# Two expert tables joined row by row and fetched by one gather per expert

## The diff under test

The host lays the two tables side by side, so that an expert has one row of 2,048 floats (8 KB): first `u`, then `v`. One gather fetches it into a pair buffer; both halves are used in the same step, and the lag of ten steps is gone. There are four pair buffers in the place of the eight rows, and two more in `kv1` once the attention of block B1 is over; three of them are in use until the mixer M00 is over. Gelu is applied step by step, VectorE makes each diagonal from the identity, gelu's result and the gate, and all 512 `v` rows go through TensorE.

```diff
-        arena = sb("arena", 1024 * ROWS)
+        arena = sb("arena", 4 * PAIR)
...
+        def pair(i):
+            return arena[:, PAIR * i:PAIR * i + PAIR] if i < 4 else kv1[:, PAIR * (i - 4):PAIR * (i - 3)]
...
             def down(n):        # TensorE
-                if on_vector(n):
-                    return
-                w.wait_ge(sig.sem("row%d" % i), landed_at["down", n])
                 w.wait_ge(*at("diag", n))
                 for h in range(2):
-                    ins = pe.matmul(bank(b), diags(n % 4), arow(i)[:, 512 * h:512 * h + 512], start=(k == 0), stop=(k == 127))
+                    ins = pe.matmul(bank(b), diags(n % 4), pair(slot_of[n])[:, 1024 + 512 * h:1536 + 512 * h], start=(k == 0), stop=(k == 127))
...
             def gelu(n):        # ScalarE
-                if k % G != G - 1:
-                    return
-                act.activation(wexp[:, c:c + G], hid[:, c:c + G], ACT.Gelu_apprx_tanh).then_inc(*up("gelu", n // G))
+                act.activation(wexp[:, c:c + 1], hid[:, c:c + 1], ACT.Gelu_apprx_tanh).then_inc(*up("gelu", n))
-            def weigh(n):
-                act.activation(diags(n % 4), ident, ACT.Copy, scale=wexp[:, c:c + 1]).then_inc(*up("diag", n))
...
             def down(n):        # VectorE
-                    v.scalar_tensor_tensor(x3[:, t, :], arow(i), wexp[:, c:c + 1], x3[:, t, :], ALU.mult,
-                                           ALU.add).then_inc(*up("accumulate", n))
+                w.wait_ge(*at("gelu", n))
+                w.wait_ge(*at("gated", l, t, k // 32))
+                if n >= 4:
+                    w.wait_ge(*at("down_mm", n - 4))
+                v.tensor_scalar(diags(n % 4), ident, wexp[:, c:c + 1], gate[t][:, k:k + 1], ALU.mult, ALU.mult).then_inc(*up("diag", n))
...
-            for kind, n, i in gathers:
+            for n, i in gathers:
-                pool.indirect_dma_start(arow(i), None, tab,
-                                        bass.IndirectOffsetOnAxis(ap=eidx[:, 128 * t + k:128 * t + k + 1], axis=0)
+                pool.indirect_dma_start(pair(i), None, tables, bass.IndirectOffsetOnAxis(ap=eidx[:, 128 * t + k:128 * t + k + 1], axis=0)
...
-        "peer_u": a["peer_u_2"], "peer_v": a["peer_v_2"],
+        "peer": np.concatenate([a["peer_u_2"], a["peer_v_2"]], axis=2).reshape(2 * 16384, PAIR),
```

More of the change, by code:

```diff
@@ L25 @@
 NSLOT = 3
[L26 to L29, removed]
+PAIR = 2048
 ADD = (0, 2)
-SHARE = (1, 2)
 WAITS = 3
@@ L237, in program @@
         den = sm[:, 800:864].rearrange("p (t h) -> p t h", t=2)
-        def arow(i):
-            return arena[:, 1024 * i:1024 * i + 1024]
+        def pair(i):
+            return arena[:, PAIR * i:PAIR * i + PAIR] if i < 4 else kv1[:, PAIR * (i - 4):PAIR * (i - 3)]
         def diags(i):
@@ L335, in tops_of @@
             return mx[:, i % 2, :], mx[:, 2 + i % 2, :]
[L338 to L346, removed]
+        tables = T["peer"]
         plan, gathers, takes, consumed = [], [], [], {}
         def make_plan(stage):
-            turns = list(range(6))
+            turns = list(range(3))
             def advance(names):
@@ L359, in advance @@
                     if names[0] == "M00" and cost == "end":
-                        turns[0:0] = [7, 6]
+                        turns.insert(0, 3)
+                    if 4 not in turns and sig.has("att_over", 1):
+                        turns[0:0] = [4, 5]
                     if cost != "end":
@@ L364, in advance, with gather @@
                 return "end"
-            def gather(kind, n):
+            def gather(n):
                 i = turns.pop(0)
                 turns.append(i)
-                gathers.append((kind, n, i))
-                plan.append((kind, n))
+                gathers.append((n, i))
+                plan.append(("up", n))
             first = ["B0"]
@@ L381, in make_plan @@
                     credit -= advance(ahead) or SIDE
-            pace, credit = FIRST / (118.0 - LAG), 0.0
+            credit = 0.0
             todo = routing + ahead + ["M01"]
[L384 to L397, removed]
+            for n in range(512):
+                i, (l, t) = n // 128, ORDER[n // 128]
+                while not sig.has("gated", l, t, min(n % 128 + 4, 127) // 32):
+                    advance(todo)
+                gather(n)
+                if n % 128 == 0:
+                    todo += [(), ("M10",), ("M11",), ("F0",)][i]
+                credit += (SECOND if i else FIRST) / 108.0
                 while todo and credit >= 1:
@@ L402, in make_plan @@
                 credit = min(credit, 1.0)
+                plan.append(("down", n))
             while todo:
@@ L789, in down @@
             def down(n):
-                t, k = ORDER[n // 128][1], n % 128
-                if on_vector(n):
-                    return
-                i = slot_of["down", n]
-                w.wait_ge(sig.sem("row%d" % i), landed_at["down", n])
+                k = n % 128
                 w.wait_ge(*at("diag", n))
@@ L1113, in gelu @@
             def gelu(n):
-                t, k = ORDER[n // 128][1], n % 128
-                if k % G != G - 1:
-                    return
-                c = 128 * t + k + 1 - G
+                c = 128 * ORDER[n // 128][1] + n % 128
                 w.wait_ge(*at("dot", n))
-                if n >= 256:
-                    w.wait_ge(*at("accumulate", 126))
-                act.activation(wexp[:, c:c + G], hid[:, c:c + G], ACT.Gelu_apprx_tanh).then_inc(*up("gelu", n // G))
-            def weigh(n):
[L1125 to L1132, removed]
-                act.activation(diags(n % 4), ident, ACT.Copy, scale=wexp[:, c:c + 1]).then_inc(*up("diag", n))
+                act.activation(wexp[:, c:c + 1], hid[:, c:c + 1], ACT.Gelu_apprx_tanh).then_inc(*up("gelu", n))
             def finish(t):
@@ L1137, in finish @@
                 yield from rms_tile(s, row_y[t], "y", at("peer_x", 2 + t, 1), at("dot", 256 + 128 * t + 127))
-            diag_held = {}
             stage = {"B0": block(0), "B1": block(1), "F0": finish(0), "F1": finish(1)}
@@ L1146, in scalar_program @@
                     gelu(n)
-                elif what == "weigh":
-                    weigh(n)
         def vector_program(v):
@@ L1395, in block @@
                     yield from heads()
+                    w.wait_ge(*at("att_values", s, len(block_units(s, t)) - 1))
+                v.nop().then_inc(*up("att_over", t))
                 yield from turn_tile(s, "o", None, b_[6:8], None)
@@ L1720, in mixer @@
                     w.wait_ge(*own.now())
-                    if l:
-                        w.wait_ge(sig.sem("row%d" % slot_of.get(("down", 128 * t + 127), 0)), landed_at.get(("down", 128 * t + 127), 16))
                     v.tensor_tensor(eidx[:, cols_], e1, e2, ALU.add).then_inc(*up("routed", l, t, hh))
@@ L1739, in dot @@
                 (l, t), k = ORDER[n // 128], n % 128
-                i, c = slot_of["up", n], 128 * t + k
-                w.wait_ge(sig.sem("row%d" % i), landed_at["up", n])
+                i, c = slot_of.get(n, 0), 128 * t + k
+                w.wait_ge(sig.sem("row%d" % i), landed_at.get(n, 16))
                 w.wait_ge(*at("xn", l, t))
-                v.tensor_tensor_reduce(out=arow(i), in0=arow(i), in1=row_y[t], scale=1.0, scalar=0.0, op0=ALU.mult, op1=ALU.add,
+                row = pair(i)[:, 0:1024]
+                v.tensor_tensor_reduce(out=row, in0=row, in1=row_y[t], scale=1.0, scalar=0.0, op0=ALU.mult, op1=ALU.add,
                                        accum_out=hid[:, c:c + 1]).then_inc(*up("dot", n))
[L1745 to L1749, removed]
-            def down(n):
[L1752 to L1759, removed]
-                    v.scalar_tensor_tensor(x3[:, t, :], arow(i), wexp[:, c:c + 1], x3[:, t, :], ALU.mult,
-                                           ALU.add).then_inc(*up("accumulate", n))
-                elif k == 127:
+            def down(n):
+                (l, t), k = ORDER[n // 128], n % 128
+                c = 128 * t + k
+                w.wait_ge(*at("gelu", n))
[3 more added lines that the diff above has]
+                v.tensor_scalar(diags(n % 4), ident, wexp[:, c:c + 1], gate[t][:, k:k + 1], ALU.mult, ALU.mult).then_inc(*up("diag", n))
+                if k == 127:
                     w.wait_ge(*at("down_mm", n))
-                    if n == 127:
-                        w.wait_ge(*at("accumulate", 126))
                     for h in range(2):
@@ L1792, in gather_program @@
             held = {}
-            for kind, n, i in gathers:
+            for n, i in gathers:
                 (l, t), k = ORDER[n // 128], n % 128
[L1795 to L1800, removed]
+                if i in held:
+                    w.wait_ge(*at("down_mm", held[i]))
+                elif i < 3:
+                    w.wait_ge(*at("key_scores", "M00", 1, 1))
+                    w.wait_ge(*at("qp", "M00", 3))
+                elif i == 3:
+                    w.wait_ge(*at("expert", "M00", 3, 1))
```

(14 more changed lines are left out.)

## The program it belongs to

```python
def peer(xn, wq, k1, k2, u_tab, v_tab):
    ...                                   # scores, top 16 of each half, top 16 of the sums, softmax
    def chunk(args):
        xi, ei, gi = args                 # 128 tokens, their 128 experts and gates
        hid = jax.nn.gelu(jnp.einsum("td,tkd->tk", xi, u_tab[ei]))
        return jnp.einsum("tk,tkd->td", gi * hid, v_tab[ei])
    out = lax.map(chunk, (xc, experts, gates))
```

## Where the time went without the edit

| | before |
|---|---|
| median of 3 runs | 2319.39 us (2314.23 to 2322.65) |
| profiled execution: time, span | 2330.06 us, 2328.3 us |
| TensorE (PE) busy, share of span | 1856.2 us, 80% |
| VectorE (DVE) busy | 1308.0 us, 56% |
| ScalarE (ACT) busy | 511.4 us, 22% |
| GpSimd (POOL) busy | 1128.8 us, 48% |
| bytes moved by DMA, mean rate | 774.31 MB, 333 GB/s |
| of these, gathers (software queue) | 536.94 MB, 61.5% of 16 engines' span |

### Profiler output for the unedited kernel

One profiled execution on the slowest core, in us unless ns is written; L12 is line 12 of the kernel. 1 busy time (PEld: TensorE's weight loads), 2 busy tenths in 40 slices (PEclk: granted clock), 3 DMA queues, 4 the chain that ended last, 5 costly groups with the idle time before them and its releaser, 6 DMA issues.

```text
span 2328.3 us, 20979 instructions
## 1 busy us (share of the span) xinstructions
PE 1856.2 (80%) x7072; PEld 1021.1 (44%) x7072; DVE 1308.0 (56%) x3454; ACT 511.4 (22%) x1138; POOL 1128.8 (48%) x1028
## 2 busy tenths in 40 slices
PE   7989988844898987775679789778989877777777
PEld 3449764721347855461236345224535422222222
DVE  2324226489635637759864844775493578544443
ACT  1322113121213213211122421212241121211111
POOL 0000000026633334556774655776575677777774
PEclk9979999957899998796799999999999999999999
DMA  8556765538999999799999999999999899999997
GB/s 348 205 197 250 274 251 216 208 127 298 355 415 369 395 382 377 272 390 340 339 362 367 342 373 384 376 362 374 372 330 377 279 367 373 362 375 406 409 408 295
DMA packets 182250, 774.31 MB, mean 333 GB/s; under 512 B 20352, under 2 KB 20608, under 8 KB 155520
## 3 DMA queue, kind: packets, MB, share of 16 engines
q0 software_dynamic: 147456, 536.94, 61.5%
q1 hardware_dynamic: 34688, 236.04, 26.1%
HBM read 771.85 MB, written 1.05 MB: 332 GB/s over the span
## 4 chain that ended last, share of the span: by engine, by line
PE 43%; POOL 19%; DVE 15%; DMA 14%; issue 7%; ACT 2%; SPq 0%; ACTq 0%; DVEq 0%; POOLq 0%
POOL arena L1805 19%; DMA arena<-in_peer_v_dram,eidx 12%; PE psum L438 11%; PE psum L800 9%; PE psum L452 8%; PE psum L641 7%; DVE arena L1743 4%; PE psum L659 3%; DMA arena<-in_peer_u_dram,eidx 2%; DVE x L1760 1%; PE psum L616 1%; DVE mixs L1597 1%; PE psum L466 1%; DVE smi L1661 1%; PE psum L563 1%
## 5 line engine op out<-in xcount | busy, mean ns | idle before, releaser
L800 PE MATMUL psum<-arena,diag 128*128 128x512 f32 x1796 | 942.0, 653 | 355.7 <-DMA arena<-in_peer_v_dram,eidx 346.4
L1805 POOL DMA_INDIRECT arena<-in_peer_u_dram,eidx x512 | 563.8, 1101 | 838.2 <-DVE eidx L1723 491.9
L1743 DVE CUSTOM_DVE_ANT_0 arena<-arena,osb 128x1024 f32<-128x1024 f32 x512 | 622.1, 1221 | 334.7 <-DMA arena<-in_peer_u_dram,eidx 333.9
L1805 POOL DMA_INDIRECT arena<-in_peer_v_dram,eidx x512 | 564.8, 1103 | 339.6 <-PE psum L800 211.3
L800 PEld LDWEIGHTS psum<-arena,diag 128*128 128x128 f32 x1796 | 329.9, 202 | 896.2 <-DMA arena<-in_peer_v_dram,eidx 618.8
L1133 ACT ACTIVATE diag<-const,wexp 128x128 f32<-128x128 f32 x449 | 173.0, 396 | 519.8 <-PE psum L800 519.3
L438 PE MATMUL psum<-ring,hT 128*128 128x512 f32 x560 | 253.1, 602 | 3.3 <-DMA ring<-in_slabs_dram 1.6
L452 PEld LDWEIGHTS psum<-hT,ring 128*128 128x128 f32 x1536 | 177.9, 193 | 17.4 <-issue 15.1
L452 PE MATMUL psum<-hT,ring 128*128 128x128 f32 x1536 | 178.3, 276 | 1.2 <-ACT hT L846 0.7
L641 PEld LDWEIGHTS psum<-hT,ring 128*128 128x128 f32 x1408 | 162.2, 194 | 4.6 <-issue 3.4
L641 PE MATMUL psum<-hT,ring 128*128 128x130 f32 x1408 | 162.3, 278 | 0.8 <-DVE hT L1188 0.8
(11 more groups left out here) (318 smaller groups left out, 1353.0 us busy)
## 6 DMA issues: line engine op xcount, KB each, us to landing
ring<-in_slabs_dram SPq DMA_DIRECT2D x206, 1024.0 KB, 7.6
arena<-in_peer_u_dram,eidx POOLq DMA_INDIRECT x512, 6.5
arena<-in_peer_v_dram,eidx POOLq DMA_INDIRECT x512, 6.5
ring<-in_slabs_dram SPq DMA_DIRECT2D x8, 768.0 KB, 6.2
ring<-in_slabs_dram SPq DMA_DIRECT2D x8, 512.0 KB, 5.8
kk<-in_keys_dram SPq DMA_DIRECT2D x2, 1024.0 KB, 8.4
rowg<-in_rows_dram SPq DMA_DIRECT2D x3, 512.0 KB, 11.2
x<-in_x_dram SPq DMA_DIRECT2D x2, 512.0 KB, 11.5
```

Of the source, the lines that this page charges most:

```text
L800: ins = pe.matmul(bank(b), diags(n % 4), arow(i)[:, 512 * h:512 * h + 512], start=(k == 0), stop=(k == 127))
L1743: v.tensor_tensor_reduce(out=arow(i), in0=arow(i), in1=row_y[t], scale=1.0, scalar=0.0, op0=ALU.mult, op1=ALU.add, accum_out=hid[:, c:c + ...
L1805: pool.indirect_dma_start(arow(i), None, tab, bass.IndirectOffsetOnAxis(ap=eidx[:, 128 * t + k:128 * t + k + 1], axis=0)).then_inc(sig.sem ...
```

## A guess before measuring

It took expert-row transfers, and for a while TensorE, to bound the kernel from the first gather on. Sum: 2319 + 45 - 88 - 13 = 2263 us, range 2175 to 2350.

## Timing with the edit

Slower: a run takes 4.3% more time than it did.

The kernel after takes 2415.03 us (median of 9 runs, 2411.15 to 2427.93), the kernel before 2320.35 us (median of 10): a ratio of 1.0426, with a 95% interval of 1.0401 to 1.045. The change made it about 95 us slower.

A forecast was written before the change was run, and what follows sets the result against it.

The forecast's parts named there:

- 45 us for more matmuls: First pass: 63 times four added matmuls at 0.493 us, 124 us against about 55 us idle on TensorE, taken as +45 us.
- 88 us gained by faster transfers: Later three passes: 409 GB/s throughout in place of 379, so about 1186 us becomes 1098, -88 us.
- 13 us gained at the end: Behind the last row: the drain of ten pairs shrinks to one, about -13 us.
- small gelu instructions in the chain from row to matmul: Between a row's arrival and its matmul: 448 more small gelu instructions, listed as added, with no time of their own.
- sentence on the other side: Rate stays 379 GB/s; TensorE, waiting for dot, gelu and diagonal, loses 124 us less 55 idle: about 2375 us; slower 0.25.
- Six pairs of buffer instead of four: Later three passes: with half the gather issues, six pairs were to give 409 GB/s throughout, within the -88 us.

## Review

### Why the prediction was wrong

It forecast 2263 us and the kernel took 2415, 95 us more than before. Its sum held 45 us for more matmuls, 88 us gained by faster transfers and 13 us gained at the end, and nothing for the lag that the change removes. That lag is the main cause of the loss: put back from step 48 of the first pass on, it returned 54 us of the 95. The first 48 steps, with too few pair buffers, account for most of what is left. Point by point:

- *What bounds the kernel, and the gain of 88 us from it.* Failed. The prediction read a DMA busy share of 0.98 to 1.02 in two late stretches as the limit of the later three passes, and let the best stretch's rate, 409 GB/s, hold throughout: 1186 us would become 1098. It held only for the last stretch, where no mixer runs beside the steps: 409 GB/s became 417. In the two middle passes the kernel after moves the same bytes in the same time (432 and 430 us, then 431 and 439) with a DMA share of 0.93 and 0.88 in place of 0.96 and 0.95. The missing lag is not the reason: with joined rows and a lag together (put back from step 48 of the first pass on) they took 426 and 432 us. A high share showed that rows were being fetched nearly all the time; it did not show that faster rows would shorten the pass. From the last dot product of the first pass to that of the last, 1208 us became 1202, with that lag 1189, not 88 less. Fetching each pair by two 4 KB gathers, with the change otherwise kept, took 2471.62 us, 57 more than one 8 KB gather; that is the price of the second gather in a kernel without a lag, not a gain over the kernel before. What else holds the middle passes near 430 us is not shown.
- *45 us for 63 more pairs of matmuls on TensorE.* Wrong in size. Moved alone into the kernel before, they cost 14 us (2334.43 us); taken out of the kernel after, they returned 10 us (2404.93 us). TensorE was not at its limit: it had been idle for 160 us of the first pass, and it ran the added matmuls at a higher granted clock.
- *The missing lag.* The prediction names it twice, as small gelu instructions in the chain from row to matmul and in its sentence on the other side, but its sum has no term for it. In the kernel after, a lag put back from step 48 of the first pass on (diagonal one step later, matmuls two) gave 2360.62 us, 54 us of the 95. The steps from 48 to the end of the first pass show it best. They took 409 us in the kernel before, 417 with all its sums on TensorE, and 415 and 417 in the kernel after with a lag put back in all steps or from step 48 on. Without a lag they took 458 us in the kernel after, 456 with VectorE's share of the sums put back, 458 with two 4 KB gathers a pair, and 463 in the kernel before with its lag taken away, whatever the row size and whoever sums. That last kernel took 2514.07 us in all. Without a lag the dot product, gelu, diagonal and matmul of one step stand one behind the other on three engines, each of which runs its own queue in order with pieces of the other work between them: over steps 80 to 112 TensorE waited 31 us for diagonals, and 5 us with the lag from step 48 on.
- *The sentence on the other side* (about 2375 us) had the direction right but its price from the wrong place: it charged 69 us of matmuls that find no idle time, where the matmuls cost 10 to 14 us.
- *Six pairs of buffer instead of four*, counted as a gain. For the first 48 steps it was the reverse. Only three pairs, later four, are there until step 35, and each is held, `v` half included, until its matmul; before, a `u` row's buffer came free after its dot product and a `v` row came in ten steps later. VectorE's waits for rows grew from 4 to 61 us there, and those steps from 184 to 242. With a lag in all steps, each pair held longer still, they took 269 us. With the lag removed and small rows kept they took 209, so part of the 58 us goes with the missing lag (some of it only put off to the end in the kernel before) and the rest with the pair buffers. That split is not exact: those kernels differ also in who makes the diagonal.
- *The drain of 13 us less behind the last row.* From the last dot product to the end 28 us became 12, as forecast, but it is no gain of its own: the ten `v` rows that the kernel before fetches behind its last `u` row now come before the last dot, and the prediction had already counted their bytes in its 1098 us. From the start of the last gather to the end, 22 us became 24.

Of gelu in single steps, the 96 us of 75 table loads looked like a suspect: 1.28 us each. (The kernel before has 119 such loads in all, the kernel after 178.) The Trainium skill, page "ScalarE: Activation LUTs", section "What ACT_TABLE_LOAD costs", gives about 1283 ns for the load and, with a drain behind it, about 2.66 us for a switch. The trace agrees on the load, 1283 ns, and shows no drain: a load that starts at 1020.51 us is followed by gelu at 1021.80 us. The kernels with a lag put back keep all 178 loads and take 415 to 417 us from step 48 on, beside 417 in the kernel before with all sums on TensorE, so with a lag the loads cost little. What they add to the chain of a step without a lag is not told apart.

Open: what remains with the lag from step 48 on, 35 us against the kernel before as measured beside it (2325.62 us), 40 by the median above. Its first 48 steps take 242 us, 58 more than before; more pair buffers for them were not tried.

### What to carry to other kernels

Before two transfers are merged into one, ask what their separation in time was doing: here the second half arrived ten steps later on purpose, and merging bound both halves to one buffer and one step. In this loop, woven over several engines that each run their queue in order, a lag of two steps brought back 54 us, while faster rows brought at most some 20; keep such a lag, and count the buffers that it needs with the larger row. And read a limit from what the next engine waits for when the resource gets faster, not from the busy share of the resource.

### What the runs showed of the hardware

- With more work TensorE was faster per matmul. In the first pass of the kernel before, 260 matmuls of 128x512 took 170.28 us (0.65 us each) at a mean granted clock of 0.84 (a mean over its two levels, 1.2 and 2.4 GHz); with all sums on TensorE, 512 took 259.33 us (0.51 us each) at 0.95. TensorE's idle time in the pass fell from 160 of 632 us to 94 of 641. With VectorE's share put back in the kernel after it was 211 of 704 us, and the clock 0.80.
- One gather of 8 KB rows moved 417 GB/s where no mixer ran beside the steps, two gathers of 4 KB rows 405 to 409 GB/s, with the same DMA share of 1.01 to 1.02. GpSimd's busy time halved, from 1128.8 to 561.5 us, as 1,024 gathers became 512: a gather of twice the bytes costs it the same (1101 and 1103 ns in the mean before, 1083 and 1127 after).
- A load of ScalarE's tables took 1283 ns, and the next instruction could start right behind it: of the 178 loads after, 110 have another instruction of ScalarE within 50 ns on either side.
